# Eight of layer 0's modulation chunks are computed inside the gated attention's levels, a chunk as 8 products of 512 columns, with x and the vectors loaded first

## What was changed

Layer 0 now works only the first four chunks (shift and scale of the mixer) ahead of the projections. The other eight are worked one in each of the eight GLA levels. They and layer 1's twelve chunks form one list of loads in two slots, behind the projections' weights. A chunk is 8 products of 512 columns, spread over four column groups of 32 whose partial sums are added by the turn, which becomes 8 small products. In the levels and in the differential attention ScalarE makes the copy (512 columns instead of 128). x, ctx and the vectors are loaded ahead of all chunks; the remaining small loads come behind the first projection's weights, and the small vector work on them behind the first normalisation.

```diff
-        modb = [tmp[:, 3072 + i * P:3072 + (i + 1) * P] for i in range(2)]
+
+        def modb(n, i):
+
+            return (qkreg if (n, i) in BOOT_MODS else wreg)[:, 4096 + i % 2 * 512:4608 + i % 2 * 512]
...
+        BOOT_MODS = [(0, i) for i in range(4)]
+        LATER_MODS = [(0, i) for i in range(4, 12)] + [(n, i) for n in range(1, DEPTH) for i in range(12)]
+
+        def turned_before(eng, n, i):
+
+            order = BOOT_MODS if (n, i) in BOOT_MODS else LATER_MODS
+            at = order.index((n, i))
+            if at >= 2:
+                product(eng, ("modt",) + order[at - 2])
...
-            return [("mod", n, i) for n in ([0] if l == 0 else []) for i in range(12)] + \
+            return [("mod", n, i) for n, i in (BOOT_MODS if l == 0 else [])] + \
                 [("in", l, i) for i in range(len(IN_LOADS))] + \
-                [("mod", n, i) for n in range(l + 1, min(l + 2, DEPTH)) for i in range(12)] + \
+                [("mod", n, i) for n, i in (LATER_MODS if l == 0 else [])] + \
                 [("out", l, 0), ("out", l, 1), ("sh", l, 0)]
...
-                s = item[2] % NSLOT if item[:2] == ("mod", 0) else m % 2
+                s = item[2] if item[0] == "mod" and item[1:] in BOOT_MODS else m % 2
...
                 def mod_rows(at, n, i):
 
 
-                    b = bank_of(pe, ("modp", n, i), "g" if n == 0 else "m")
-                    w = loaded(pe, at, ("mod", n, i))[:, 0:4096].rearrange("p (k n c) -> p k c n", k=KO, c=KO)
+                    b = bank_of(pe, ("modp", n, i), "g" if (n, i) in BOOT_MODS else "m")
+                    w = loaded(pe, at, ("mod", n, i))[:, 0:4096].rearrange("p (k n) -> p k n", k=KO)
                     for k in range(KO):
-                        for g in range(4):
-                            last = mm(b[32 * g:32 * g + 32, 0:P].rearrange("p (a n) -> p a n", a=2), cnd[:, k, :],
-                                      w[:, k, 2 * g:2 * g + 2, :], start=(k == 0), stop=(k == KO - 1))
+                        g = k % 4
+                        last = mm(b[32 * g:32 * g + 32, :], cnd[:, k, :], w[:, k, :], start=(k < 4), stop=(k >= 4))
                     done(last, ("modp", n, i))
...
+                    b = bank_of(pe, ("modt", n, i), "l" if n == 0 and (n, i) not in BOOT_MODS else "g")
                     r = slice(i % 2 * 64, i % 2 * 64 + 64)
-                    pick = ident.rearrange("p (g r) -> p g r", r=32)[:, :, 0:2]
-                    for a in range(2):
-                        last = mm(b[r, a * 8:(a + 1) * 8].rearrange("p (g s) -> p g s", s=2), modb[i % 2][:, a * 64:(a + 1) * 64],
-                                  pick, start=True, stop=True)
+                    for c in range(KO):
+                        last = mm(b[r, 2 * c:2 * c + 2], modb(n, i)[:, c * 64:(c + 1) * 64], const("pick"), start=True, stop=True)
                     done(last, ("modt", n, i))
...
                 if l == 0:
-                    for i in range(12):
+                    for i in range(len(BOOT_MODS)):
                         mod_rows(0, 0, i)
                         if i == 0:
-                            boot(pe)
+                            early(pe)
                         else:
                             mod_turned(0, i - 1)
-                    mod_turned(0, 11)
+                    mod_turned(0, len(BOOT_MODS) - 1)
...
+                    if l == 0:
+                        mod_rows(0, *LATER_MODS[v])
+                        if v:
+                            mod_turned(*LATER_MODS[v - 1])
...
+                if l == 0:
+                    mod_turned(*LATER_MODS[NL - 1])
...
+            def early_loads():
+                name = "early_loaded"
+                load(Xt[:, 0:2, :], x[0].rearrange("(t p) d -> p t d", p=P), name)
+                load(cst[:, 0:EARLY_WIDTH], consts[:, 0:EARLY_WIDTH], name)
+                load(Xt[:, 2:4, :], ctx[0].rearrange("(t p) d -> p t d", p=P), name)
+                for i, g in enumerate((g_pre_mix, g_post_mix, g_pre_ffn, g_post_ffn)):
+                    load(vec[:, :, i, :], g.rearrange("l (p k) -> p l k", k=KO), name)
+                for l in range(DEPTH):
+                    load(vec[:, l, 4:10, :], b_mod[l].rearrange("(j p k) -> p j k", j=6, k=KO), name)
+
             def boot_loads():
-                load(Xt[:, 0:2, :], x[0].rearrange("(t p) d -> p t d", p=P))
-                load(cst[:, 0:EARLY_WIDTH], consts[:, 0:EARLY_WIDTH])
-                load(Xt[:, 2:4, :], ctx[0].rearrange("(t p) d -> p t d", p=P))
-                for i, g in enumerate((g_pre_mix, g_post_mix, g_pre_ffn, g_post_ffn)):
-                    load(vec[:, :, i, :], g.rearrange("l (p k) -> p l k", k=KO))
+                name = "boot_loaded"
                 for l in range(DEPTH):
-                    load(vec[:, l, 4:10, :], b_mod[l].rearrange("(j p k) -> p j k", j=6, k=KO))
-                    load(diffg[:, l * 128:(l + 1) * 128], diff_norm_g[l].partition_broadcast(P))
-                    load(tmp[:, l * 256:(l + 1) * 256], diff_lambda[l].rearrange("a b -> (a b)").partition_broadcast(P))
-                    load(retl[:, l * 8:(l + 1) * 8], ret_decay_logit[l].rearrange("a b -> (a b)").partition_broadcast(P))
-                load(hreg[:, 0:len(LEVELS) * P], level_masks)
+                    load(diffg[:, l * 128:(l + 1) * 128], diff_norm_g[l].partition_broadcast(P), name)
+                    load(lamp[:, l * 256:(l + 1) * 256], diff_lambda[l].rearrange("a b -> (a b)").partition_broadcast(P), name)
+                    load(retl[:, l * 8:(l + 1) * 8], ret_decay_logit[l].rearrange("a b -> (a b)").partition_broadcast(P), name)
+                load(mskf, level_masks, name)
...
             sp.dma_start(cr[:, 1, :], c_ctx.rearrange("(p k) -> p k", k=KO)).then_inc(sem("cond_loaded"), 16)
...
+            early_loads()
             for l in range(DEPTH):
...
-                    if l == 0 and m == 3:
+                    if l == 0 and item == ("in", 0, 0):
                         boot_loads()
-                    if l == 0 and item == ("in", 0, 0):
+                    if l == 0 and item == ("in", 0, 1):
                         late_loads()
...
+                def mod_copy(n, i):
+
+                    key = ("modp", n, i)
+                    b = product(act, key)
+                    turned_before(act, n, i)
+                    copy(modb(n, i).rearrange("p (c n) -> p n c", c=KO), b[:, :].rearrange("p (n c) -> p n c", c=KO), key)
...
+                    boot_exps()
...
+                    if l == 0 and n:
+                        mod_copy(*LATER_MODS[n - 1])
...
+                    if l + 1 < DEPTH and 1 <= u <= 12:
+                        mod_copy(l + 1, u - 1)
...
                 if l == 0:
                     normalised(0, 0)
                     normalised(0, 1)
-                    for i in range(12):
+                    for i in range(len(BOOT_MODS)):
                         mod_copy(0, i)
                         if i:
                             mod_column(0, i - 1)
-                    mod_column(0, 11)
-                    mod_gains(0)
+                    mod_column(0, len(BOOT_MODS) - 1)
...
+                    mod_gains(0, (SC1,), "modded")
                     normalised(0, 2)
                     normalised(0, 3)
-
-                if l == 0:
+                    boot(dve)
+                    V.tensor_copy(mskt[:, :], mskf)
...
+                    if l == 0 and v:
+                        mod_column(*LATER_MODS[v - 1])
+                if l == 0:
+                    mod_column(*LATER_MODS[NL - 1])
+                    taken(dve, ("modt", 0, 2 * SH2))
+                    taken(dve, ("modt", 0, 2 * SH2 + 1))
+                    mod_gains(0, (GT1, SC2, GT2), "gained")
```

More of the change, by code:

```diff
@@ L104, in shape_constants @@
     tk = np.arange(TILES * TOPK)[None, :]
+    c["pick"] = (t % 32 == np.arange(2)[None, :]).astype(f)
     c["pair1"] = (TOPK * (tk // TOPK * P + i[:, None]) + tk % TOPK + 1).astype(f)
@@ L116 @@
 CONSTS, MASKS = shape_constants()
-EARLY = ("ident", "ones", "row", "pair1")
+EARLY = ("ident", "ones", "row", "pair1", "pick")
 CONSTS = {k: CONSTS[k] for k in list(EARLY) + [k for k in CONSTS if k not in EARLY]}
@@ L176, in hybrid_block @@
         rsc = hreg[:, 3072:4096]
+        lamp, prod4, mskf = vreg[:, 4096:4608], vreg[:, 4608:4864], vreg[:, 4864:4864 + len(LEVELS) * P]
         small = tmp[:, 3448:4096]
@@ L291, in wait, with early @@
                     self.eng.wait_ge(self.s, self.n)
-        BOOT_LOADS, LATE_LOADS = 16, 11
+        BOOT_MODS = [(0, i) for i in range(4)]
[5 more added lines that the diff above has]
+                product(eng, ("modt",) + order[at - 2])
+        EARLY_LOADS, BOOT_LOADS, LATE_LOADS = 9, 7, 11
+        def early(eng):
+            eng.wait_ge(sem("early_loaded"), 16 * EARLY_LOADS)
         def boot(eng):
@@ L322, in loaded @@
         def loaded(eng, l, item):
-            dmas = 0
```

(105 more changed lines are left out.)

## What the kernel has to compute

```python
mod = silu(c) @ w_mod[l] + b_mod[l]              # (1024) @ (1024, 6144), also for c_ctx
shift1, scale1, gate1, shift2, scale2, gate2 = split(mod, 6)
h = rms_norm(x, g_pre_mix) * (1 + scale1) + shift1
p = h @ w_in[l]                                  # (512, 1024) @ (1024, 3088)
m = merge(retention(p), gated_linear(p), diff_attention(p)) @ w_out[l]
x = x + gate1 * rms_norm(m, g_post_mix)
h = rms_norm(x, g_pre_ffn) * (1 + scale2) + shift2
x = x + gate2 * rms_norm(experts(h) + shared(h), g_post_ffn)
```

## The kernel as it stood

| what | value |
|---|---|
| median of three runs | 2185.25 us |
| profiled execution's own time | 2183.86 us |
| its span in the trace | 2182.0 us |
| TensorE matmul busy | 1795.5 us (82%) |
| modulation products (`L377`), both layers | 1152 with 32 weight columns and 128 moving columns, 70.5 us busy |
| mean granted TensorE clock | 0.92 |
| DMA, mean over the span; first slice of 54.5 us | 257 GB/s; 291 GB/s |
| experts' products (`L825`, operand `wreg`) | 1152 with 64 weight columns and 512 moving columns, 282.2 us busy |
| share of the chain that ended last | TensorE 58%, DMA 25%, VectorE 7%, ScalarE 4% |

### Profiler output for the unedited kernel

How to read it: one execution, slowest core, us unless ns; L and a number is a source line. 1 busy time by engine, 2 the same in 40 slices (tenths; PEclk the granted TensorE clock), 3 DMA queues, 4 the chain that set the end, 5 groups by cost and what they waited for, 6 DMA issues and landing times.

```text
span 2182.0 us, 25173 instructions
## 1 busy us (share of the span) xinstructions
PE 1795.5 (82%) x9192; PEld 918.8 (42%) x9192; DVE 502.6 (23%) x1132; ACT 434.6 (20%) x841; POOL 184.6 (8%) x310
## 2 busy tenths in 40 slices
PE   1899997979978899797978389967878878789783
PEld 1544474664533344343434255545533333334331
DVE  1100155542531111010101610255421000011004
ACT  2120123353111111111111330235211111111111
POOL 0000000000011111111111000000011111111110
PEclk7999997989899999899989699979889999999997
DMA  8921210841549989999996712200659999999973
GB/s 291 363 97 39 77 39 1 307 157 43 228 153 416 413 356 417 417 381 418 392 416 256 292 40 77 77 1 0 251 216 416 413 412 406 400 402 380 413 291 135
DMA packets 142368, 561.86 MB, mean 257 GB/s; under 512 B 23578, under 2 KB 24292, under 8 KB 107108
## 3 DMA queue, kind: packets, MB, share of 16 engines
q1 hardware_dynamic: 119828, 520.08, 60.1%
q0 software_dynamic: 22464, 40.94, 5.0%
q10 hardware_dynamic: 16, 0.00, 0.0%
HBM read 610.23 MB, written 41.94 MB: 299 GB/s over the span
## 4 chain that ended last, share of the span: by engine, by line
PE 58%; DMA 25%; DVE 7%; issue 4%; ACT 4%; SPq 3%; POOLq 0%; DVEq 0%; POOL 0%; ACTq 0%
DMA wreg<-in_w_exp_up 22%; PE bank L825 18%; PE bank L404 7%; PE bank L410 6%; PE bank L846 5%; PE bank L712 4%; PE bank L377 3%; PE bank L736 2%; SPq L955 2%; DVE areg L1758 1%; PE bank L813 1%; SPq L877 1%; PE bank L811 1%; PE bank L505 1%; PE bank L687 1%
## 5 line engine op out<-in xcount | busy, mean ns | idle before, releaser
L825 PE MATMUL bank<-wreg,hreg 128*64 128x512 f32 x1152 | 282.2, 646 | 71.5 <-DMA wreg<-in_w_exp_up 70.1
L825 PE MATMUL bank<-qkreg,hreg 128*64 128x512 f32 x576 | 272.3, 629 | 46.8 <-issue 46.8
L825 PE MATMUL bank<-vreg,hreg 128*64 128x512 f32 x576 | 272.7, 629 | 0.0
L825 PEld LDWEIGHTS bank<-wreg,hreg 128*64 128x64 f32 x1152 | 93.0, 149 | 257.6 <-issue 257.5
L1713 DVE TENSOR_TENSOR tmp<-tmp,bank 128x256 f32<-128x256 f32 x72 | 30.3, 422 | 668.3 <-ACT tmp L1252 668.3
L825 PEld LDWEIGHTS bank<-qkreg,hreg 128*64 128x64 f32 x576 | 81.6, 145 | 216.5 <-issue 216.2
L404 PE MATMUL bank<-hreg,wreg 128*128 128x512 f32 (+2 forms) x416 | 159.8, 544 | 0.0
L410 PE MATMUL bank<-wreg,hreg 128*128 128x512 f32 (+1 forms) x384 | 157.0, 569 | 2.7 <-ACT hreg L1035 2.7
L1252 ACT ACTIVATE tmp<-bank 128x256 f32<-128x256 f32 x72 | 27.6, 383 | 622.0 <-PE bank L825 622.0
L846 PE MATMUL bank<-wreg,tmp 128*64 128x512 f32 x576 | 131.5, 597 | 24.0 <-issue 22.8
L846 PE MATMUL bank<-qkreg,tmp 128*64 128x512 f32 x288 | 130.3, 595 | 24.5 <-issue 24.5
(11 more groups left out here) (257 smaller groups left out, 2098.5 us busy)
## 6 DMA issues: line engine op xcount, KB each, us to landing
wreg<-in_w_exp_gate SPq DMA_DIRECT2D x72, 1024.0 KB
wreg<-in_w_exp_up SPq DMA_DIRECT2D x72, 1024.0 KB
wreg<-in_w_exp_down SPq DMA_DIRECT2D x72, 1024.0 KB
wreg<-in_w_mod SPq DMA_DIRECT2D x18, 2048.0 KB, 8.7
qkreg<-in_w_exp_gate SPq DMA_DIRECT2D x36, 1024.0 KB
qkreg<-in_w_exp_up SPq DMA_DIRECT2D x36, 1024.0 KB
qkreg<-in_w_exp_down SPq DMA_DIRECT2D x36, 1024.0 KB
vreg<-in_w_exp_gate SPq DMA_DIRECT2D x36, 1024.0 KB
```

The costliest lines, as they stand in the source:

```text
L825: last = mm(bank[2 + h][i * SLOTS:(i + 1) * SLOTS, :].rearrange("p (a n) -> p a n", a=2), xT[:, k, i * SLOTS:(i + 1) * SLOTS], w[i][:, :, ...
```

## A guess before measuring

TensorE was taken to set the pace in all changed stages except the start, which streams modulation weights, with loads pacing the changed differential attention; -56 + 3 + 18 - 14 = -49 us gives 2136 us, between 2120 and 2154 us.

## On the chip

New time over old: 0.9823, so faster.

The changed kernel takes 2144.78 us (median, 2143.25 to 2149.17) against 2184.98 us before in the same comparison. The ratio is 0.9823 with a 95% interval of 0.9805 to 0.9841, so it is faster by about 40 us. Its profiled span is 2141.4 us against 2182.0, and the spans differ by 40.6 us.

A forecast was written before the change was run, and what follows sets the result against it.

The forecast's parts named there:

- The front: Start, before the first projection: about 14 MB at 291 GB/s must land, so it starts at 47 us, 56 us saved.
- The 3 us for a lower clock and the small vector work: First projection: about 3 us lost to a lower granted clock after the idle start and small vector work behind the first tiles.
- The levels: Gated attention's levels: TensorE nearly always busy, so added products lengthen each 4.76 us level; 18 us in all, loads fit.
- the term of 1.2 us for a chunk's 8 products: Levels: a chunk's 8 products of 512 columns, 0.44 us each alone, overlap in four column groups and add 1.2 us.
- The fallback named in the forecast: Levels: a chunk's 8 products take 3.5 us if the column groups don't overlap.
- The turn: Levels: the turn's 8 small products add 1.0 us per level.
- The term of the sum: Levels in total: 8 x 2.2 = 18 us added by chunk products and turns.
- The overlap of the column groups: Chunk products: experts' products with 64 weight columns run two at a time at 0.245 us, so four column groups should overlap further.
- The differential attention: Its units: 4.5 us of TensorE work, so the load sets the pace, 6.48 to near 5.3 us; 14 us saved.
- The rest: Experts and layer 1: stay as they are, no term in the sum.
- The feared way to a slower kernel: Twenty loads land one at a time, 8.54 us after issue, products don't overlap: levels +62 us, +9 us overall, about 2194 us.

## Afterwards

### Why the total was right and two of its terms were not

The forecast was 2136 us in a range of 2120 to 2154 us; the measured 2144.78 us lies in it, 9 us above the centre. The main cause of the 40 us is the front: the first projection starts at 43.5 us instead of 103.2 us, because 17 MB of modulation weights no longer have to land and be worked before it, and because x and the vectors land first. The eight chunks moved behind it cost 23 us of TensorE time in the levels. Two kernels that differ in this move alone, all else being as changed, show 44.9 us won in the front for 23.7 us paid in the levels, 1.9 to 1.

- **The front.** The forecast took the bytes that must land before the first projection, about 14 MB, at the 291 GB/s of the page's first slice, and put the start at 47 us. It was 43.5 us, ended by the landing of the first projection's weights, so the mechanism held and the gain was 59.7 instead of 56 us. The bytes were right: 335 GB/s on average up to 43.4 us make 14.5 MB. The rate was too low, as the slice it came from holds a slack that the change removes: before, TensorE did nothing from 20 to 40 us, the next chunks' loads were issued one by one at 35.0, 44.1 and 56.3 us, and from 40 to 60 us the loads ran at 213 GB/s. The move carries most of the gain: with all twelve chunks ahead again, but the new order and form kept, the start was at 88.4 us and the kernel took 2171.24 us (ratio to before 0.9927 against 0.9823 with the move). The order of the loads is worth 10.1 us of front: with x and the vectors behind the chunks again the kernel took 2157.55 us.
- **The 3 us for a lower clock and the small vector work.** 1.7 us of it showed at the start of the projections, as the first 16 records at a granted clock of 0.80 (8.83 us instead of 7.11). What the small vector work costs by itself was not taken apart.
- **The levels.** The forecast said that TensorE bounds a level, so what is added lengthens it by its own time. Between neighbouring levels that held to 0.01 us: 1.85 + 1.02 = 2.87 us added, 7.64 - 4.76 = 2.88 us longer. The failed step is the term of 1.2 us for a chunk's 8 products. It rested on "7.11 / 16 = 0.44 us" for one product of 512 columns, but 16 is the number of records, and one product of float32 leaves two of them: the projection's loop issues 8 products per bank and the trace counts 16. A product alone costs 7.11 / 8 = 0.89 us there and 6.87 / 8 = 0.86 us in the next bank. Eight of them, four at a time, would make 8 x 0.86 / 4 = 1.72 us; 1.85 us were measured. The same slip stands in the description of the kernel: the old form has 32 products of 128 columns, which the trace shows as 64 records, and the 1152 of its table are records too, those of 18 of the 24 chunks. The fallback named in the forecast, 3.5 us for products that do not overlap, is by the same count 6.9 us. In part luck hid the slip: 1.2 us stands for 2.9 products at a time (8 x 0.44 / 1.2), and 3.7 came. The turn was forecast at 1.0 us without a working and took 1.02 us.
- **The tail of the levels.** The term of the sum was 18 us. The added TensorE work is 8 x 2.87 = 23.0 us, and the stretch from the levels' first scores to the retention became 24.1 us longer. It did not spread evenly: in the last levels some of the added work fell into a wait that the kernel before had for VectorE, and behind them came the last turn at half clock (1.84 us) and products of 3.52 us that took 1.74 us before. From the last group of scores to the retention the granted clock was 0.76 on average, against 0.90 before. The forecast had nothing for this.
- **The overlap of the column groups.** It was expected and is there: a record of 512 columns alone keeps TensorE 0.43 us, and in a chunk 1.85 / 16 = 0.116 us, 3.7 of 4 possible. The Trainium skill, in "TensorE: Matmul & The Clock Gate", section "Why this matters for your kernels", says that products with few output rows run side by side when each output lies in its own group of 32 PSUM partitions, and gives a gain of 2.38 for three groups of 32 rows by 512 columns. The trace agrees, with 3.7 for four groups.
- **The differential attention.** The forecast took a unit from 6.48 us to 5.3 us, the time of a chunk's load, with 4.5 us of TensorE work under it: a saving of 12 x 1.2 = 14 us. The stage gained 5.9 us, and three numbers were off. The 6.48 us are a short unit; over eight chunks the mean was 6.82 us before, and 6.52 us after. TensorE's work is 43.4 / 8 = 5.4 us, not 4.5. And a load's 5.3 us were too few: at 340 GB/s, with at most two loads in flight, 2.1 MB take 6.2 us. The loads do set the pace, but not alone: of 8.7 us in which TensorE was idle, it waited 6.0 for loads and 1.8 for ScalarE's copy of a chunk, which is 512 columns wide now. With half of the bytes loaded the distance fell to 5.82 us, the waits for loads were gone, and the stage was 6.8 us shorter.
- **The form of a chunk.** With a chunk's products, copy and turn in their old form, but the move and the new order kept, the kernel took 2160.94 us, 16.2 us more than changed: a level lasted 8.94 us, and the differential attention 106.7 us, as long as before the change.
- **The rest.** The experts and layer 1 were left out of the sum, and took 1703.1 us against 1703.9.

The two large misses have one sign: +6 us in the levels and +8 us in the differential attention, against -4 us in the front and -1 us each in the small terms and in all that follows, give 8 of the 9 us between forecast and measurement. That the total came out so close is in part this offset. The feared way to a slower kernel, one load at a time, did not come in the levels: with 7.64 us per level each load had landed before its products were due, and no wait for a load stands in the chain there. In the differential attention a milder form of it did come. What stays open is whether a third slot would bring the loads there to the 386 GB/s that they reached with up to four in flight; it was not tried. Nor was a kernel tried in which VectorE makes the wide copy.

### What to carry to other kernels

When a stage at the start waits for weights, count which bytes the first long stretch of work really needs, and move the rest to where the memory is idle; the price is the engine time of the moved work in a stage that this engine bounds, and neighbouring pieces of the chain show it. Before dividing a busy time by a count, check from the loop in the code how many records one operation leaves. Take the pace of a stage over many units and not from one pair. A stream of loads through two slots is priced best at the rate that such a stream shows (340 GB/s here, and 386 in the front), and shortening the engine work beside it gains only down to that rate.

### What the runs showed of the hardware

- The modulation loads of 2 MB reached 386 GB/s with up to four in flight (all twelve chunks ahead), and 340 GB/s at a DMA share of 0.96 with at most two (the changed kernel's differential attention). The time to landing there halved with the bytes, from 10.2 to 5.3 us, so little of it can be a fixed delay here.
- A float32 product of 512 columns leaves two records and takes 0.86 us alone; in four column groups of 32 a product takes 0.23 us (1.85 / 8).
- A chunk's products took 1.85 us at a granted clock of 1.00 and 3.64 us at one of 0.50 (with all twelve chunks ahead, at 73.23 us), which is the lower of the two levels, 1.2 against 2.4 GHz. TensorE had waited there for loads again and again, 10.6 us idle in 45. The very first chunk of the changed kernel took 3.68 us as well, after 18.8 us without work, though the trace gives a granted clock of 1.00 for it.
- ScalarE's copy of a chunk's 512 columns into a reordered place took 1.05 us, against 0.60 us for a copy of 512 columns in order:

```profile
256.29 0.60 ACT L1057 ACTIVATE tmp<-bank 128x512 f32<-128x512 f32 x1 [1.07 <-PE bank L527]
258.17 1.05 ACT L1057 ACTIVATE wreg<-bank 128x512 f32<-128x512 f32 x1 [1.29 <-PE bank L401]
```
